# An fp32 mixture-of-experts trunk on one core: experts with more than 128 tokens computed with raw fp32 weights as the stationary operand

## The chip, the cores and the metric

The kernel runs on one core of a Trainium2 chip. The metric is the device time of one execution, in microseconds; it is taken over several executions, and one more execution is recorded by the hardware profiler. Five engines work side by side: TensorE (PE in the rows; PEld is its loading of stationary operands), VectorE (DVE), ScalarE (ACT), GpSimd (POOL) and SyncE (SP), which here issues the transfers from the device's memory (DMA). They meet through semaphores.

## What is computed

Two residual layers over 256 tokens of width 1024, all in float32, and a last RMS norm. The change touches the second layer's expert block alone, which takes some two thirds of the time:

```python
# t: 256 x 1024; w_gate, w_up: 8 x 1024 x 3584; w_down: 8 x 3584 x 1024
logits = (t @ w_router).astype(jnp.float32)
top_vals, top_idx = lax.top_k(logits, TOP_K)          # TOP_K = 2
gates = jax.nn.softmax(top_vals, axis=-1)
combine = jnp.sum(jax.nn.one_hot(top_idx, N_EXPERTS, dtype=jnp.float32) * gates[..., None], axis=1)
out = jnp.zeros_like(t)
for e in range(N_EXPERTS):                            # 8 experts
    out = out + combine[:, e:e + 1] * swiglu(t, w_gate[e], w_up[e], w_down[e])
# swiglu(h, g, u, d) = (silu(h @ g) * (h @ u)) @ d
```

The kernel computes an expert only for the tokens that chose it. How many these are is known only while it runs.

## The kernel before

**Weights.** Each expert's 44 MB come in 42 units (`JOB`) of 1 MB (128 x 2048 floats): 28 units of gate and up columns (`u < 4 * EC`: two units of gate and two of up for each of `EC` = 7 chunks of 512 hidden columns), then 14 units of the down matrix. SyncE loads them in a fixed order into six slots, `raw`; a load waits until its slot is free, which the semaphore `lo_done` tells. `gm(j, u)` numbers the units through the whole program. The plain float32 product is not used for the weights. Instead ScalarE rounds each unit to a reduced float type (`whi`, line 483, counted by `hi_done`), VectorE subtracts that from the raw unit (`wlo`, line 781, counted by `lo_done`), and TensorE multiplies with both parts. `whi` and `wlo` have three slots (`RING`), and both engines work three units ahead of TensorE, so `lo_done` frees a slot of `raw` some units before TensorE reaches that unit.

**Classes.** The tokens of an expert are gathered as columns, and so are their low parts. An expert's class `cls` counts how many of the limits 64, 128 and 192 its number of tokens exceeds. Class 0 packs the high and the low parts of up to 64 tokens into one stationary tile of 128 columns (the "folded" form), and adds the halves afterwards (lines 1677 and 1695). Class 1 takes high and low parts of up to 128 tokens as two tiles; class 2 adds a second folded tile, and class 3 two more full ones. For each unit `products` walks through these cases with nested tests of `cls` on TensorE. The stationary operand is a tile of 128 tokens, the moving one is 512 weight columns. Counted in matmuls a unit, class 0 has 8, class 1 has 12, class 2 has 20:

```python
for dst, a_hi, _, b_hi, _, first, _ in cells(0):
    pe.matmul(dst, a_hi, b_hi, start=first, stop=False)
with pe.If(cls > 0):
    ...                                   # low tokens x whi, second tile
pe.wait_ge(lo_done, g + 1)
for dst, a_hi, _, _, b_lo, _, final in cells(0):
    last = pe.matmul(dst, a_hi, b_lo, start=False, stop=final)
last.then_inc(pe_half, 1)
```

**Around the units.** After the gate's units `fold_gate` adds the halves of the folded tile; ScalarE applies silu, VectorE multiplies by the up result, and `turn_chunk` turns the chunk by 128 x 128 blocks so that tokens stand in columns again (`ea_hi`, `ea_lo`). At `u` = 1 `scatter(j)` multiplies the results of the expert before (`y_hi`, `y_lo`) by a matrix of zeros and ones (`put_r`) to bring them back to their tokens, 16 matmuls of 512 columns, and VectorE adds them to `x` with the gate's weight (`add_outputs`, line 1201). `turn_pick` at `u` = 7 turns the selection matrices. At `u` = 31 to 38 the eight calls of `gather(j + 1, r)` collect the tokens of the next expert into `g_hi` and `g_lo`. Experts 0 to 6 are the body of a loop on each engine (`each_expert`), expert 7 is written out behind it. The order on each engine is the order of the code.

## Time and profile before

| | |
|---|---|
| median of 3 executions | 1682.19 us (1681.84 to 1851.0) |
| the profiled execution | 1679.45 us, of which its span is 1677.6 us |
| PE busy | 1579.3 us, 94% of the span |
| VectorE busy | 1180.6 us, 70% |
| ScalarE busy | 1030.1 us, 61% |
| transfers | 425.84 MB, mean 254 GB/s |
| TensorE's granted clock, mean over the span | 0.974 of full speed |

How to read it: the span is the time from the first to the last instruction of the core. An engine's busy time is the time in which it executes something; the ends of matmuls are modelled, so a busy PE can overlap with its successor, and the time that one matmul really takes from the stream is the distance between two starts. A float32 matmul appears as two records of weight load and matmul, each of which passes the moving columns twice; a matmul of the reduced type appears as one record. "issue" is idle time in which an engine waited for nothing that the profile shows.

### The profile page before, as it was taken

What the parts mean: (1) busy time and instruction counts of PE and PEld (TensorE: products, weight loads), DVE (VectorE), ACT (ScalarE), POOL (GpSimd) and SP (SyncE); (2) the same over time, 40 slices, a digit from 0 to 9 for tenths busy, and PEclk for the clock granted to TensorE, in tenths of its full rate; (3) what the DMA queues carried; (4) which work ended last, traced back from release to release, by engine and by line L of the source; (5) the groups of instructions that cost most, each with busy time, mean ns of one, the idle gap of its engine ahead of it and who ended that gap; (6) DMA issues with size and microseconds to landing.
All of it is one profiled execution on the core that took longest, in us unless ns stands there. A gap on an engine that the chain in (4) does not pass through costs nothing.

```text
span 1677.6 us, 21509 instructions
## 1 busy us (share of the span) xinstructions
PE 1579.3 (94%) x7183; PEld 1251.7 (75%) x7184; DVE 1180.6 (70%) x971; ACT 1030.1 (61%) x959; POOL 29.4 (2%) x35
## 2 busy tenths in 40 slices
PE   8988999999798999999999999999999999988986
PEld 6866888878476787887677888888888777666764
DVE  4634645457977998878995555455554699998897
ACT  5455534346546887777884444444454589888784
POOL 0000000003300000000000000000000000000000
PEclk9979999999798999999999999999999999999998
DMA  9511555527054999999997566665665699999995
GB/s 343 185 51 50 176 178 185 183 83 251 1 175 140 376 405 384 363 333 316 385 401 264 195 204 202 196 198 199 202 202 198 226 372 405 387 391 400 365 381 202
DMA packets 184409, 425.84 MB, mean 254 GB/s; under 512 B 8197, under 2 KB 11445, under 8 KB 184279
## 3 DMA queue, kind: packets, MB, share of 16 engines
q1 hardware_dynamic: 184278, 423.86, 70.9%
q8 instruction: 112, 1.84, 0.4%
q14 instruction: 19, 0.15, 0.0%
HBM read 422.77 MB, written 1.06 MB: 253 GB/s over the span
## 4 chain that ended last, share of the span: by engine, by line
PE 70%; ACT 8%; issue 7%; DMA 7%; DVE 7%; DVEq 1%; ACTq 1%; SPq 0%
PE ps L1618 12%; PE ps L1633 12%; PE ps L1621 7%; PE ps L1260 6%; PE ps L1262 6%; PE ps L1261 6%; ACT whi L483 5%; PE ps L1630 5%; PE ps L1624 5%; DMA raw<-in_od_exp_down_dram 4%; DVE wlo L781 3%; PE ps L1695 2%; PE ps L1677 1%; DMA raw<-in_od_exp_gate_dram 1%; PE ps L1302 1%
## 5 line engine op out<-in xcount | busy, mean ns | idle before, releaser
L781 DVE TENSOR_TENSOR wlo<-raw,whi 128x2048 fp32r<-128x2048 f32 x399 | 909.6, 2291 | 380.7 <-ACT whi L483 377.6
L483 ACT CAST whi<-raw 128x2048 fp32r<-128x2048 f32 x399 | 762.0, 1912 | 433.5 <-PE ps L1633 239.8
L1618 PE MATMUL ps<-whi,g_hi 128*128 128x512 f32 x896 | 275.2, 429 | 23.2 <-ACT e_a L739 17.3
L1633 PE MATMUL ps<-wlo,g_hi 128*128 128x512 f32 x896 | 246.2, 396 | 6.2 <-issue 4.9
L1618 PEld LDWEIGHTS ps<-whi,g_hi 128*128 128x128 f32 x896 | 164.1, 190 | 87.9 <-issue 32.4
L1633 PEld LDWEIGHTS ps<-wlo,g_hi 128*128 128x128 f32 x896 | 168.4, 188 | 48.3 <-issue 5.6
L1618 PE MATMUL ps<-whi,ea_hi 128*128 128x512 f32 x448 | 123.7, 397 | 4.5 <-ACT e_a L739 4.5
L1633 PE MATMUL ps<-wlo,ea_hi 128*128 128x512 f32 x448 | 124.4, 399 | 3.1 <-DVE wlo L781 2.7
L1633 PEld LDWEIGHTS ps<-wlo,ea_hi 128*128 128x128 f32 x448 | 82.7, 188 | 29.2 <-DVE wlo L781 10.5
L1618 PEld LDWEIGHTS ps<-whi,ea_hi 128*128 128x128 f32 x448 | 79.4, 189 | 20.8 <-ACT whi L483 5.1
L1621 PE MATMUL ps<-whi,g_lo 128*128 128x512 f32 x336 | 92.1, 395 | 0.0
L1621 PEld LDWEIGHTS ps<-whi,g_lo 128*128 128x128 f32 x336 | 63.1, 188 | 15.3
L1262 PE MATMUL ps<-whi,f_lo 128*128 128x512 f32 (+1 forms) x192 | 72.8, 379 | 0.0
L1260 PE MATMUL ps<-whi,f_hi 128*128 128x512 f32 (+1 forms) x192 | 72.3, 376 | 0.0
L1261 PE MATMUL ps<-wlo,f_hi 128*128 128x512 f32 (+1 forms) x192 | 72.1, 375 | 0.0
L1624 PE MATMUL ps<-whi,g_hi 128*128 128x512 f32 x224 | 61.3, 395 | 0.0
L1630 PE MATMUL ps<-wlo,g_hi 128*128 128x512 f32 x224 | 61.3, 395 | 0.0
L1677 PE MATMUL ps<-e_raw,kept 128*128 128x512 f32 x98 | 52.5, 618 | 7.5 <-DVE x L1201 6.0
L1695 PEld LDWEIGHTS ps<-kept,e_a 128*128 128x128 f32 x392 | 50.3, 191 | 3.2
L1695 PE MATMUL ps<-kept,e_a 128*128 128x128 f32 x392 | 51.7, 275 | 0.0
L1260 PE MATMUL ps<-whi,e_hi 128*128 128x512 f32 x128 | 50.8, 397 | 0.5 <-DVE wlo L781 0.5
L1261 PE MATMUL ps<-wlo,e_hi 128*128 128x512 f32 x128 | 51.0, 399 | 0.0
(303 smaller groups left out, 2055.2 us busy)
## 6 DMA issues: line engine op xcount, KB each, us to landing
raw<-in_od_exp_gate_dram SPq DMA_DIRECT2D x112, 1024.0 KB, 7.3
raw<-in_od_exp_up_dram SPq DMA_DIRECT2D x112, 1024.0 KB, 7.3
raw<-in_od_exp_down_dram SPq DMA_DIRECT2D x112, 1024.0 KB, 9.3
raw<-in_ev_w_in_dram SPq DMA_DIRECT2D x12, 1024.0 KB, 11.3
raw<-in_ev_ffn_gate_dram SPq DMA_DIRECT2D x11, 1024.0 KB, 5.1
raw<-in_ev_ffn_up_dram SPq DMA_DIRECT2D x11, 1024.0 KB, 5.2
raw<-in_ev_ffn_down_dram SPq DMA_DIRECT2D x11, 1024.0 KB, 4.9
raw<-in_od_w_in_dram SPq DMA_DIRECT2D x10, 1024.0 KB, 5.1
```

Of the source, the lines that this page charges most:

```text
L483: act.copy(whi[:, r, :], raw[:, s, :]).then_inc(hi_done, 1)
L781: dve.tensor_tensor(wlo[:, r, :], raw[:, s, :], whi[:, r, :].bitcast(F32), ALU.subtract).then_inc(lo_done, 1)
L1260: pe.matmul(dst, a_hi, b_hi, start=start, stop=False)
L1261: pe.matmul(dst, a_hi, b_lo, start=False, stop=False)
L1262: return pe.matmul(dst, a_lo, b_hi, start=False, stop=stop)
L1618: pe.matmul(dst, a_hi, b_hi, start=first, stop=False)
L1621: pe.matmul(dst, a_lo, b_hi, start=False, stop=False)
L1624: pe.matmul(dst, a_hi, b_hi, start=first, stop=False)
L1630: pe.matmul(dst, a_hi, b_lo, start=False, stop=final)
L1633: last = pe.matmul(dst, a_hi, b_lo, start=False, stop=final)
L1677: pe.matmul(ps[:, 6, :], kept[:, K_FOLD:K_FOLD + P], e_raw[:], start=True, stop=True).then_inc(S["e_tr"], 1)
L1695: last = pe.matmul(ps[:, (0 if c == EC - 1 else 4) + t, i * P:(i + 1) * P], e_a[:, t, i * P:(i + 1) * P], kept[:, K_FOLD:K_FOLD + P], star ...
```

## The change

Experts of up to 128 tokens keep the way with `whi` and `wlo`. The limits of the classes become 64, 128 and 136 (`WIDE`), and TensorE, ScalarE and VectorE test once per expert whether `cls` is below 2. From 129 tokens on a second, whole pass is taken:

- TensorE takes the raw float32 unit from `raw` as the stationary operand, in 16 blocks of 128 x 128, and lets the gathered tokens (`g_w`, later `ea_w`, plain float32) move over them, 136 columns at a time. Above 136 tokens 16 more matmuls with the remaining 120 columns follow; they stand inside a test of `cls` in each unit. Results come out with hidden columns on partitions, so the folding and the turning of the chunks fall away; silu and product work on 1024 elements a partition at once.
- ScalarE and VectorE make no `whi` and `wlo` in such a pass. TensorE increments `lo_done` itself, with the first matmul of the next unit, and so frees the slot of `raw`. If the next expert has at most 128 tokens, both engines make the first three units' parts for it at the end of the pass.
- At its end the result stands turned; both engines copy it out (`y_w`), TensorE turns it back by 16 transposes (`wide_out`), and the split into `y_hi` and `y_lo` follows.
- `scatter` takes the class of the expert before (`was`): 8 matmuls for up to 128 tokens, 16 above. For classes 0 and 1 each unit has two written-out forms behind one test.
- The gathers copy only 128 columns into `g_hi` and `g_lo`, or all 256 into `g_w`.

The core of the diff:

```diff
+WIDE = P + 8
...
+                ea_w = sb("ea_w", [P, E_FF // P, SEQ], F32, tmp)
...
+            g_w = sb("g_w", [P, KD, SEQ], F32, moe)
...
-                if not last or u + RING < JOB:
-                    hi(gm(j, u + RING), (G_MOE + u + RING) % RAW, 16 * (JOB // RAW) * j + 16 * ((G_MOE + u + RING) // RAW + 1))
+                    high_out(0)
+                if u + RING < JOB:
+                    hi_of(j, u + RING)
+                elif not last:
+                    with act.If(nxt < 2):
+                        hi_of(j, u + RING)
...
+                for c in range(EC):
+                    act.wait_ge(pe_half, gm(j, 4 * c + 2))
+                    act.wait_ge(S["e_ufree"], EC * j + c)
+                    act.activation(e_a[:].rearrange("p t c -> p (t c)"), ps[:, 0:2, :].rearrange("p b c -> p (b c)"),
+                                   ACT.Silu).then_inc(S["e_silu"], 2)
+                    if c == 1:
+                        put_out(j)
+                if not last:
+                    for r in range(GATHERS):
+                        gathered(j + 1, r, nxt)
+                    for u in range(JOB, JOB + RING):
+                        with act.If(nxt < 2):
+                            hi_of(j, u)
+                act.wait_ge(pe_half, gm(j, JOB))
+                act.activation(y_w[:, 0:4, :].rearrange("p k s -> p (k s)"), ps[:, 4:6, :].rearrange("p b c -> p (b c)"),
+                               ACT.Copy, scale=0.5).then_inc(S["e_hi"], EC)
+                act.wait_ge(S["e_tr"], 2 * EC * j + EC)
+                high_out(1)
+                act.wait_ge(S["e_tr"], 2 * EC * j + 2 * EC)
+                high_out(0)
...
+            for i, most in enumerate((H, P, WIDE)):
+                last = dve.tensor_scalar(over_f[:, i, :], ps[:, 4, 0:N_EXP], float(most), None, ALU.is_gt)
...
+                    dve.wait_ge(pe_half, gm(j, 4 * c + 4))
+                    dve.wait_ge(S["e_silu"], 2 * EC * j + (2 * c + 2))
+                    dve.tensor_tensor(ea_w[:, 4 * c:4 * c + 4, :].rearrange("p k s -> p (k s)"),
+                                      ps[:, 2:4, :].rearrange("p b c -> p (b c)"),
+                                      e_a[:].rearrange("p t c -> p (t c)"), ALU.mult).then_inc(S["e_ufree"], 1)
+                    if c == 1 and not last:
+                        dve.wait_ge(S["pt_mm"], j + 1)
+                        make_pick(j + 1)
+                dve.wait_ge(pe_half, gm(j, JOB))
+                dve.tensor_scalar(y_w[:, 4:8, :].rearrange("p k s -> p (k s)"), ps[:, 6:8, :].rearrange("p b c -> p (b c)"),
+                                  0.5, None, ALU.mult).then_inc(S["e_lo"], EC)
+                if not last:
+                    with dve.If(nxt < 2):
+                        dve.wait_ge(lo_done, gm(j, JOB))
+                        lo_of(j, JOB)
+                low_out(j, 1)
+                low_out(j, 0)
+                if not last:
+                    for u in range(JOB + 1, JOB + RING):
+                        with dve.If(nxt < 2):
+                            lo_of(j, u)
...
+            def split_unit(j, u, folded):
+                g = gm(j, u)
+                if u < 4 * EC:
+                    c = u // 4
                     if u % 4 == 0 and c:
                         pe.wait_ge(S["e_silu"], 2 * EC * j + 2 * c)
                     if u % 4 == 2 and c:
                         pe.wait_ge(S["e_ufree"], EC * j + c)
...
+                pe.wait_ge(hi_done, g + 1)
+                for dst, a_hi, _, b_hi, _, first, _ in unit_cells(u):
+                    pe.matmul(dst, a_hi, b_hi, start=first, stop=False)
+                if not folded:
+                    for dst, _, a_lo, b_hi, _, _, _ in unit_cells(u):
+                        pe.matmul(dst, a_lo, b_hi, start=False, stop=False)
+                pe.wait_ge(lo_done, g + 1)
+                for dst, a_hi, _, _, b_lo, _, final in unit_cells(u):
+                    last = pe.matmul(dst, a_hi, b_lo, start=False, stop=final)
+                last.then_inc(pe_half, 1)
...
+            def wide_unit(j, u, cls, first):
+                s, r = (G_MOE + u) % RAW, (G_MOE + u) % RING
+                kn = 4 if u < 4 * EC else 2
+                parts = [whi[:, r, :].bitcast(F32), wlo[:, r, :].bitcast(F32)] if first and u < RING else [raw[:, s, :]]
+                blocks = 4 if u < 4 * EC else KD
...
+                def cells(cs):
+                    for i, part in enumerate(parts):
+                        for k in range(kn):
+                            for b in range(blocks):
+                                start = opens and i == 0 and k == 0 and b % 2 == 0 and cs.start == 0
+                                dst = ps[:, bank + b // 2, b % 2 * SEQ + cs.start:b % 2 * SEQ + cs.stop]
+                                yield dst, cols_view(part, kn)[:, k, b * P:(b + 1) * P], tokens(k, cs), start
+                def free_previous(ins):
+                    if u > (RING if first else 0):
+                        ins.then_inc(lo_done, 1)
+                c = u // 4
+                if u < 4 * EC:
+                    if u % 4 == 0 and c:
+                        pe.wait_ge(S["e_silu"], 2 * EC * j + 2 * c)
+                    if u % 4 == 2 and c:
+                        pe.wait_ge(S["e_ufree"], EC * j + c)
+                else:
+                    if u == 4 * EC:
+                        pe.wait_ge(S["e_silu"], 2 * EC * j + 2 * EC)
+                        pe.wait_ge(S["pt_ev"], j + 1)
+                    pe.wait_ge(S["e_ufree"], EC * j + ((u - 4 * EC) // 2 + 1 if u < GATHER_AT else EC))
+                if len(parts) == 1:
+                    pe.wait_ge(raw_in[s], slot_landed(j, u))
+                else:
+                    pe.wait_ge(lo_done, gm(j, u + 1))
+                todo = list(cells(slice(0, WIDE)))
+                for i, (dst, w_, a_, start) in enumerate(todo[:-1]):
+                    ins = pe.matmul(dst, w_, a_, start=start, stop=True, skip_group_check=True)
+                    if i == 0:
+                        free_previous(ins)
+                with pe.If(cls > 2):
+                    for dst, w_, a_, start in cells(slice(WIDE, SEQ)):
+                        pe.matmul(dst, w_, a_, start=start, stop=True, skip_group_check=True)
+                dst, w_, a_, start = todo[-1]
+                pe.matmul(dst, w_, a_, start=start, stop=True, skip_group_check=True).then_inc(pe_half, 1)
+            def wide_out(j):
+                pe.wait_ge(S["e_hi"], EC * (j + 1))
+                pe.wait_ge(S["e_lo"], EC * (j + 1))
+                for t in (1, 0):
+                    for b in range(KD):
+                        last = pe.transpose(ps[:, Y_BANK[t][b // 4], b % 4 * P:(b % 4 + 1) * P],
+                                            y_w[:, b, t * P:(t + 1) * P], ident)
+                        if t == 1 and b == 0:
+                            last.then_inc(lo_done, 1)
+                    last.then_inc(S["e_tr"], EC)
...
-            def scatter(j):
+            def scatter(j, was):
 
                 pe.wait_ge(S["y_lo_s"], j + 1)
                 for bank, t, h in SCATTER:
-                    hs = slice(h * C, (h + 1) * C)
-                    for n in range(2):
-                        pe.matmul(ps[:, bank, :], put_r[:, n, t, :], y_hi[n][:, hs], start=n == 0, stop=False)
-                        last = pe.matmul(ps[:, bank, :], put_r[:, n, t, :], y_lo[n][:, hs], start=False, stop=n == 1)
-                    last.then_inc(S["sc_mm"], 1)
+                    pe.matmul(ps[:, bank, :], put_r[:, 0, t, :], y_hi[0][:, h * C:(h + 1) * C], start=True, stop=False)
+                with pe.If(was > 1):
+                    for y in (y_hi[1], y_lo[1]):
+                        for bank, t, h in SCATTER:
+                            pe.matmul(ps[:, bank, :], put_r[:, 1, t, :], y[:, h * C:(h + 1) * C], start=False, stop=False)
+                for bank, t, h in SCATTER:
+                    pe.matmul(ps[:, bank, :], put_r[:, 0, t, :], y_lo[0][:, h * C:(h + 1) * C],
+                              start=False, stop=True).then_inc(S["sc_mm"], 1)
...
+            def around(j, u, was, last):
+                if u == LEAD - 1:
+                    scatter(j, was)
+                if u == 7:
+                    pe.wait_ge(S["sc_add"], 4 * j + 4)
+                    turn_pick()
...
             def expert(j, last):
-                cls, whole = class_of(pe, j), whole_of(pe, j)
-                for u in range(JOB):
-                    unit(j, u, cls)
...
+                cls, was = class_of(pe, j), class_of(pe, j - 1)
+                pe.wait_ge(S["ga_ev"], GATHERS * j + GATHERS)
+                with pe.If(cls < 2):
+                    for u in range(JOB):
+                        with pe.If(cls < 1):
+                            split_step(j, u, True)
+                        with pe.Else():
+                            split_step(j, u, False)
+                        around(j, u, was, last)
+                with pe.Else():
+                    for u in range(JOB):
+                        wide_step(j, u, cls)
+                        around(j, u, was, last)
```

The first place is a unit of weights on TensorE. `g_hi` and `g_lo` are the gathered tokens, `whi` and `wlo` the parts of the weights. Before, unit 0 of an expert (any class) reads:

```order
1733 L1618 MATMUL ps<-whi,g_hi 128x512 x4
1734 L1619 COMPARE_AND_BRANCH
1735 L1621 MATMUL ps<-whi,g_lo 128x512 x4
1736 L1622 COMPARE_AND_BRANCH
1737 L1624 MATMUL ps<-whi,g_hi 128x512 x4
1738 L1625 COMPARE_AND_BRANCH
1739 L1627 MATMUL ps<-whi,g_lo 128x512 x4
1740 L1625 UNCONDITIONAL_BRANCH
1741 L1630 MATMUL ps<-wlo,g_hi 128x512 x4
1742 L1622 UNCONDITIONAL_BRANCH
1743 L1633 MATMUL ps<-wlo,g_hi 128x512 x4
```

In the changed kernel, unit 3 of an expert in the second pass, in the loop, reads as follows. The first test asks whether this is expert 0 (its first units have their parts made before the class is known).

```order
2390 L1812 COMPARE_AND_BRANCH
2391 L1753 ISA
2392 L1758 MATMUL ps<-g_w,raw 128x136 x15
2393 L1761 COMPARE_AND_BRANCH
2394 L1763 MATMUL ps<-g_w,raw 128x120 x16
2395 L1761 UNCONDITIONAL_BRANCH
2396 L1765 MATMUL ps<-g_w,raw 128x136
2397 L1812 UNCONDITIONAL_BRANCH
```

Four groups of 4 matmuls by 512 columns and two more around nested tests have become 15 + 1 float32 matmuls by 136 columns around one test, whose 16 matmuls by 120 columns are jumped over up to 136 tokens. A row of the listing is one matmul of the program, so each of the float32 ones stands for two records of the profile.

The second place is `scatter`, on TensorE at `u` = 1. Before, its first rows of 16 are:

```order
1757 L1726 MATMUL ps<-ea_hi,put_r 128x512
1758 L1727 MATMUL ps<-ea_lo,put_r 128x512
1759 L1726 MATMUL ps<-ea_hi,put_r 128x512
1760 L1727 MATMUL ps<-ea_lo,put_r 128x512
1761 L1726 MATMUL ps<-ea_hi,put_r 128x512
```

Now it is:

```order
1752 L1834 MATMUL ps<-ea_hi,put_r 128x512 x4
1753 L1835 COMPARE_AND_BRANCH
1754 L1838 MATMUL ps<-ea_hi,put_r 128x512 x4
1755 L1838 MATMUL ps<-ea_lo,put_r 128x512 x4
1756 L1835 UNCONDITIONAL_BRANCH
1757 L1840 MATMUL ps<-ea_lo,put_r 128x512 x4
```

The eight matmuls of the second tile are behind a test, and every bank is finished only in the last four.

## Rows read from the trace of the kernel before

**Rows 1.** Page: engines' busy time; stretches by expert: us, busy time and count, clock, DMA share, GB/s

```profile
PE 1579.3 (94%) x7183; PEld 1251.7 (75%) x7184; DVE 1180.6 (70%) x971; ACT 1030.1 (61%) x959; POOL 29.4 (2%) x35
...
core 0: us, PE busy (x) PEld busy (x) DVE busy (x) ACT busy (x) POOL busy (x), PEclk, DMA share, GB/s
497.70:631.30 133.60, 124.43 (x585) 97.45 (x583) 119.16 (x126) 105.36 (x93) 0.00 (x0) 0.95 0.84 312
631.30:764.10 132.80, 131.41 (x606) 107.18 (x606) 110.53 (x70) 94.77 (x70) 0.00 (x0) 1.00 0.99 357
...
875.20:1098.30 223.10, 221.82 (x1012) 179.22 (x1012) 120.45 (x84) 105.69 (x91) 0.00 (x0) 1.00 0.65 218
1098.30:1319.90 221.60, 221.60 (x1012) 178.98 (x1011) 118.05 (x84) 104.87 (x93) 0.00 (x0) 1.00 0.61 200
1319.90:1430.80 110.90, 104.17 (x478) 81.50 (x476) 103.11 (x69) 94.95 (x78) 0.00 (x0) 0.98 0.97 358
1430.80:1544.80 114.00, 104.14 (x479) 80.66 (x478) 106.12 (x69) 96.78 (x76) 0.00 (x0) 1.00 1.04 393
```

**Rows 2.** Lines 1621 (class 1 up) and 1630 (class 2): duration ns, first and last start

```profile
L1621 PE MATMUL ps<-whi,g_lo x336: 392/394/403, 633.7 to 1244.4; 128*128 128x512 f32 x168
...
L1630 PE MATMUL ps<-wlo,g_hi x224: 392/394/399, 879.4 to 1246.2; 128*128 128x512 f32 x112
```

**Rows 3.** Timeline of PE, one unit of expert 4: start us, us, what

```profile
1121.35 1.10 PE L1618 MATMUL ps<-whi,g_hi 128*128 128x512 f32 x4
...
1125.09 1.09 PE L1633 MATMUL ps<-wlo,g_hi 128*128 128x512 f32 x4
1126.02 1.09 PE L1618 MATMUL ps<-whi,g_hi 128*128 128x512 f32 x4
```

**Rows 4.** Timelines of float32 matmuls: 64, 512 and 128 moving columns, and transposes

```profile
465.78 2.51 PE L1538 MATMUL ps<-oproj,poT 128*128 128x64 f32 x21
...
1130.68 0.60 PE L1689 MATMUL ps<-kept,e_a 128*128 128x128 f32 x4
1131.12 1.06 PE L1695 MATMUL ps<-kept,e_a 128*128 128x128 f32 x8
1131.93 1.18 PE L1618 MATMUL ps<-whi,g_hi 128*128 128x512 f32 x4
...
1136.69 1.02 PE L1677 MATMUL ps<-e_raw,kept 128*128 128x512 f32 x2
```

**Rows 5.** Timelines of PE: scatter's first matmul and what follows the last; one gather likewise

```profile
1107.48 0.40 PE L1726 MATMUL ps<-ea_hi,put_r 128*128 128x512 f32 x1
...
1111.14 1.10 PE L1618 MATMUL ps<-whi,g_hi 128*128 128x512 f32 x4
...
1267.41 0.28 PE L1607 MATMUL ps<-pick,h_hi 128*128 128x256 f32 x1
...
1268.35 1.09 PE L1618 MATMUL ps<-whi,ea_hi 128*128 128x512 f32 x4
```

**Rows 6.** Timeline of all engines, expert 4 to expert 5; in brackets the idle time

```profile
1319.70 1.10 PE L1618 MATMUL ps<-whi,g_hi 128*128 128x512 f32 x4
1319.90 1.08 ACT L726 CAST ea_hi<-ps 128x512 fp32r<-128x512 f32 x2 [2.76 <-PE ps L1633]
...
1321.57 1.09 PE L1618 MATMUL ps<-whi,g_hi 128*128 128x512 f32 x4
1322.70 1.28 DVE L1157 TENSOR_TENSOR ea_lo<-ps,ea_hi 128x512 fp32r<-128x512 f32 x2
1323.90 2.28 DVE L781 TENSOR_TENSOR wlo<-raw,whi 128x2048 fp32r<-128x2048 f32 x1
...
1331.61 2.72 DVE L1201 SCALAR_TENSOR_TENSOR x<-ps,comb,x 128x512 f32<-128x512 f32 x4
```

**Rows 7.** Timeline: PE's first unit of expert 3, and the second of expert 6

```profile
876.50 1.20 PE L1618 MATMUL ps<-whi,g_hi 128*128 128x512 f32 x4 [1.28 <-issue]
...
1436.14 1.20 PE L1633 MATMUL ps<-wlo,g_hi 128*128 128x512 f32 x4 [1.08 <-issue]
```

**Rows 8.** Waits of PE, experts 5 to 7: in total, times, longest

```profile
PE ps L1633 <- issue: 4.9, 2, 3.9
```

More of the change, by code:

```diff
@@ L754, in _ @@
             act.wait_ge(S["route"], 1)
+            cls0 = class_of(act, 0)
             for r in range(GATHERS):
[L756 removed]
+                gathered(0, r, cls0)
             def expert(j, last):
                 act.activation(std[:, NORMS, 0:1], eps[:], ACT.Silu)
[L760 to L762 removed]
+                cls, nxt = class_of(act, j), None if last else class_of(act, j + 1)
+                with act.If(cls < 2):
+                    for u in range(JOB):
+                        step(j, u, cls, nxt, last)
+                with act.Else():
+                    wide_pass(j, nxt, last)
@@ L1159, in step @@
-                    ins.then_inc(S["y_lo_s"], 1)
-                if not last or u + RING < JOB:
-                    lo(gm(j, u + RING), (G_MOE + u + RING) % RAW)
+                    low_out(j, 0)
+                if u + RING < JOB:
+                    lo_of(j, u + RING)
+                elif not last:
+                    with dve.If(nxt < 2):
+                        lo_of(j, u + RING)
                 if u % 4 == 1 and 4 < u <= 4 * EC + 1:
-                    b0 = 0 if c == EC else 4
                     blk = slice(4 * c - 4, 4 * c)
-                    turned = [ps[:, b0 + t, :].rearrange("p (k s) -> p k s", k=4) for t in range(2)]
-                    def high_ready():
+                    turned = ps[:, 0 if c == EC else 4, :].rearrange("p (k s) -> p k s", k=4)
+                    with dve.If(cls > 0):
@@ L1195, in step, with low_out, wide_pass @@
                     make_pick(j + 1)
+            def low_out(j, t):
+                for h in range(2):
+                    hs = slice(h * C, (h + 1) * C)
+                    dve.wait_ge(S["y_hi_s"], 2 * j + (1 if t else h + 1))
+                    last = dve.tensor_tensor(y_lo[t][:, hs], ps[:, Y_BANK[t][h], :], y_hi[t][:, hs].bitcast(F32),
+                                             ALU.subtract)
+                if t == 0:
+                    last.then_inc(S["y_lo_s"], 1)
+            def wide_pass(j, nxt, last):
+                for c in range(EC):
+                    if c == 0:
+                        add_outputs(j)
+                    dve.wait_ge(pe_half, gm(j, 4 * c + 4))
[14 more added lines that the diff above has]
+                low_out(j, 1)
+                low_out(j, 0)
+                if not last:
+                    for u in range(JOB + 1, JOB + RING):
+                        with dve.If(nxt < 2):
+                            lo_of(j, u)
             def add_outputs(j):
@@ L1208, in _ @@
             dve.memset(put_r[:].bitcast(F32), 0.0)
-            for part in (ea_hi, ea_lo):
-                last = dve.memset(part[:, 0:8, :].bitcast(F32), 0.0)
+            for part in y_hi + y_lo:
+                last = dve.memset(part.bitcast(F32), 0.0)
             last.then_inc(S["y_lo_s"], 1)
@@ L1226, in expert @@
             def expert(j, last):
-                cls = class_of(dve, j)
-                for u in range(JOB):
-                    step(j, u, cls, last)
+                cls, nxt = class_of(dve, j), None if last else class_of(dve, j + 1)
+                with dve.If(cls < 2):
+                    for u in range(JOB):
+                        step(j, u, cls, nxt, last)
+                with dve.Else():
+                    wide_pass(j, nxt, last)
             each_expert(dve, expert)
@@ L1669, in unit @@
-                products(g, cls, cells)
-            def fold_gate(j, c, whole):
-                with pe.If(whole < 1):
-                    pe.wait_ge(S["e_silu"], 2 * EC * j + (2 * c + 1))
-                    if c == 0:
-                        pe.wait_ge(S["sc_add"], 4 * j + 1)
-                    pe.matmul(ps[:, 6, :], kept[:, K_FOLD:K_FOLD + P], e_raw[:], start=True, stop=True).then_inc(S["e_tr"], 1)
-            def turn_chunk(j, c, cls):
+                    pe.wait_ge(S["e_lo"], EC * j + (EC - 1 if v == 0 else v // 2 + 1))
```

310 lines of the change are left out of this document (130 added, 180 removed).

## The prediction

> **What bounds the kernel now.** I read the page first, then the stretches by expert, then the timeline inside one expert, and at last the handovers. The page has TensorE at 94% of the span with VectorE at 70% and ScalarE at 61% [rows 1], so TensorE is the first suspect; but an average over experts of different classes says little. The stretches say more: an expert lasts 111 to 114 us where it has few tokens, 132.8 us for expert 1, and 223.1 and 221.6 us for experts 3 and 4 [rows 1]. In these two PE is busy all the time and the transfers run at 200 to 218 GB/s, against 393 in expert 6, where VectorE with 106.12 of 114 us is close behind. So the two long experts are bound by TensorE alone, and the short ones by several things at once. That experts 3 and 4, and no others, are of class 2 is seen from line 1630: its 224 matmuls on gate and up units (two experts of 28 units of 4) all start between 879.4 and 1246.2 us, while line 1621, which class 1 runs too, has 336 and starts with expert 1 [rows 2]. Counting the reference's own top-2 choices gives 129 and 130 tokens for them and 13 to 75 for the others. Both are therefore under the new limit of 136.
>
> **The long experts now.** From one unit's first matmul to the next is 1126.02 - 1121.35 = 4.67 us, 20 matmuls at 0.2335 [rows 3]. 42 units are 196.1 us. The rest of 221.6: seven folds of 0.86 (two records whose starts are 1.02 - 0.59 = 0.43 apart) are 6.0; seven turnings of 1131.93 - 1130.68 = 1.25 are 8.8 [rows 4]; scatter is 1111.14 - 1107.48 = 3.66, and a gather of eight matmuls 0.94, one of four half that, 5.6 for all eight [rows 5]; turning the selection takes about 1. The sum is 221.2: nothing else is on the path.
>
> **The long experts then.** A unit has 16 float32 matmuls, 32 pairs of weight load and matmul, each passing 136 columns twice. No row has 136 columns. Bounds from both sides: 21 pairs by 64 columns take 2.51 us to the last one's end, (2.51 - 0.27)/20 = 0.112 each; 8 pairs by 128 columns (1.06 - 0.275)/7 = 0.112 as well; a pair by 512 columns 0.43 [rows 4]. So there is a floor of 0.112 that does not depend on the columns up to 128, and 0.43/1024 = 0.42 ns for a passed column above it. 272 passed columns are 0.114. A reduced matmul of 256 columns takes 0.94/8 = 0.118 [rows 5], 0.011 more than its columns. I take 0.116, with 0.112 and 0.119 as ends.
> 42 x 32 x 0.116 = 155.9 us. The Trainium skill (TensorE: Matmul & The Clock Gate, LDWEIGHTS) has a weight load last its columns divided by 1.2 GHz, 107 ns for 128, and the floor in the rows agrees; by it alone the units would be 143 us.
> Folds and turnings go. Gathers (5.6) and the selection (1) stay. Scatter is 1.8 in expert 3, whose predecessor is small, and 3.7 in expert 4. New at the end: both engines copy 1024 columns (two copies of 512 last 1.08 on ScalarE, 1.28 on VectorE [rows 6]), on the path because TensorE waits for them, then 16 transposes at (0.60 - 0.27)/3 = 0.11 [rows 4], 1.8: together 3.1. Silu (two banks, about 1.1) and product (1.3) each have two units of 3.7 us as cover, and a unit's transfer of 2.7 us at 393 GB/s fits in 3.7 too; should these covers go, each chunk would cost up to 1.3. That makes 155.9 + 6.6 + 1.8 + 3.1 = 167.4 and 169.3 us.
>
> **Code that is jumped over.** TensorE now jumps over the whole small form at the start of a long expert, and over the long form at the end of a small one; inside, four units of the loop's body have a second form for expert 0. Rows show what a jump back to the loop's start costs now: PE idles 1.28 us before expert 3 with "issue" as the reason, and another 1.08 in the second unit of expert 6 [rows 7], with 3.9 as the longest such wait [rows 8]. I put 3 us on each long expert (0 to 8) and 1 us on each of five ends of small ones (0 to 3.9), where VectorE's own delay at `add_outputs` hides part.
>
> **The handover to expert 5.** Now `whi` and `wlo` of its first three units are ready when expert 4 ends at 1319.9, and VectorE is at `add_outputs` 11.7 us later [rows 6]. In the changed kernel VectorE does after the end: copy 1.3, a wait for the first transpose about 2, one `wlo` 2.3, four lows of results 2.6, two more `wlo` 4.6, and two of its own ahead of `add_outputs` 4.6: 17.4. The fold of unit 2 waits for that. 5.7 us later, of which little is won back, as VectorE is busy 103 of 111 us in expert 5 [rows 1]: I take +5 (0 to 8). VectorE loses nothing at the change to expert 3, whose units need no parts.
>
> **Small gains.** Scatter's 8 matmuls less are 1.8 us in expert 1, which is bound by PE (131.41 of 132.80 busy [rows 1]). In the small experts the fold of unit 2 waits for VectorE's order of work, so nearly nothing is won; with ScalarE's narrower copies and the end I take 3 in all.
>
> **The sum.** Expert 3: 223.1 - 167.4 - 3 = 52.7; expert 4: 221.6 - 169.3 - 3 = 49.3. 1679.45 (the profiled execution) - 102.0 + 5 + 5 - 3 = 1584.5. The median of the runs is 2.7 above the profiled execution, so 1587.
>
> **Rivals.**
> A. *The jump inside every unit.* Each unit of a long expert now jumps over 16 float32 matmuls. Against a stall: a class-0 unit jumps over 16 matmuls as well, and comes 1321.57 - 1319.70 = 1.87 us after its predecessor, just 8 x 0.2335 [rows 6]. For it: 16 float32 matmuls are 32 pairs, twice the code, the stream before the jump has pairs of 0.116 and not 0.2335, which gives the sequencer half the time ahead, and waits of up to 3.9 us for "issue" exist [rows 8]. A stall of 0.5 us a unit adds 84 x 0.5 = 42: about 1629. From 0.8 us a unit on the time is within 2% of before.
> The Trainium skill (Runtime: NRT & Kernel Launch, Instruction fetch mechanics) says that a taken branch whose target is outside the fetched window must wait for a transfer of that page. The row on class 0 shows no such wait at its distance, and the waits behind the loop's jump may be it.
> B. *The weight loads are not hidden (slower).* If in a long run of float32 matmuls the load of the next block starts only when the matmul ends, a pair is 0.112 + 0.114 = 0.226. The long experts would take 1344 x 0.11 = 148 us more each: 1587 + 296 = 1883. It decides from 0.156 a pair on: (221.6 - 11.7)/1344. Against it stand 21 and 8 pairs in a row at 0.112 [rows 4]; for it only that these runs are short.
> The Trainium skill (TensorE: Matmul & The Clock Gate, What overlaps and what doesn't) has weight loads overlap running matmuls only where their row groups differ, which here they do not. The rows disagree: 0.112 has no room for both one after the other.
> C. *More than 136 tokens as the chip counts them.* Then the 16 matmuls by 120 columns run too, 32 x 0.112 = 3.6 us a unit, 150 us an expert: about 1887. A count off by 7 is not likely.
> D. *The handover grows.* If TensorE's late freeing of slots leaves expert 5 and its followers short of data, which now come at up to 393 GB/s [rows 1], they lose what the ring held ahead, three units of 2.7 us, and again after expert 5: about 1587 + 16 = 1603. For it: now three parts and up to six raw units stand ready at a handover, then five. Against it: expert 5 has 358 GB/s, under the 393 reached later.
>
> **Numbers.** The sum holds with 0.72 (its own ends: 0.112 a pair, -11, and no cost for jumps and handover, -16, give 1560; 0.119, +8, and the dear ends, +10, +3 and +14, give 1622, not all at once). D has 0.10, A 0.11, B 0.04, C and a low clock in the long runs together 0.03. The range 1560 to 1620 takes in D and the cheaper part of A. 2% of the median is 34 us, about what a measurement of this kernel can tell from no change: faster (below 1648) 0.90, the dear part of A within 2% 0.04, slower 0.06.
>
> **What would show it.** Each long expert at about 170 us, with PE busy nearly throughout and full clock; pairs of line 1758 (`ps<-g_w,raw`) with starts 0.116 apart, 15 matmuls (30 pairs) in 3.5 us; unit after unit every 3.7 us without idle at line 1765 (else A); 16 transposes behind an idle of about 1.3 at the end; transfers at some 260 GB/s in these experts; waits of 1 to 5 us for "issue" at the experts' starts; `add_outputs` of expert 5 about 17 us after expert 4's last unit. Wrong would be: pairs of 0.15 and more (B), line 1763 executed (C), small experts longer by more than 2 us each (the jumps), or idle PE in expert 5 that waits for transfers (D).

## The result, and the profile after

| | before | after |
|---|---|---|
| median | 1683.2 us (4 executions) | 1632.07 us (1630.06 to 1634.27, 4 executions) |
| ratio | | 0.970 (0.968 to 0.972) |
| the profiled execution, its span | 1679.45, 1677.6 us | 1634.27, 1632.5 us |

One of the four executions of the kernel before took 1851.0 us, in a slower state that the ratio leaves out.

The change wins 51 us. The forecast was 1587 us, a win of 95, with 1560 to 1620 as the range: the sign is right, and the time is 45 us above the forecast and 12 above the range.

The page of the changed kernel has these lines; the last two are the groups of matmuls with which a unit starts in a small expert and in a long one (time in all, mean ns, idle time before).

```profile
PE 1473.9 (90%) x7971; PEld 1232.6 (76%) x7972; DVE 974.1 (60%) x827; ACT 843.5 (52%) x821; POOL 29.1 (2%) x35
...
PE 67%; issue 10%; ACT 8%; DVE 7%; DMA 5%; DVEq 1%; ACTq 0%; SPq 0%
...
L1705 PE MATMUL ps<-whi,g_hi 128*128 128x512 f32 x672 | 212.2, 439 | 55.3 <-issue 39.4
L1758 PE MATMUL ps<-g_w,raw 128*128 128x136 f32 x1680 | 209.6, 284 | 25.4 <-issue 25.4
```

TensorE is still the engine of the chain, but "issue", idle time without a releaser, holds 10% of it, 7% in the page of before. It stands ahead of both kinds of matmul. The stretches by expert, with the columns of [rows 1], from expert 1 on (the first three rows answer to experts 1, 2 and 3):

```profile
634.40:778.80 144.40, 131.05 (x597) 106.53 (x596) 110.18 (x68) 93.23 (x70) 0.00 (x0) 0.95 0.91 326
778.80:893.10 114.30, 103.19 (x471) 80.95 (x470) 102.73 (x65) 91.85 (x74) 0.00 (x0) 0.97 0.97 362
893.10:1074.70 181.60, 167.16 (x1408) 166.34 (x1408) 13.64 (x17) 14.15 (x20) 0.00 (x0) 0.96 0.73 253
1074.70:1258.30 183.60, 171.13 (x1432) 169.92 (x1432) 16.06 (x20) 19.09 (x25) 0.00 (x0) 0.96 0.71 242
1258.30:1374.50 116.20, 106.84 (x494) 83.89 (x494) 108.62 (x70) 94.83 (x79) 0.00 (x0) 0.99 0.98 365
1374.50:1496.20 121.70, 102.85 (x471) 81.02 (x470) 106.08 (x67) 95.05 (x77) 0.00 (x0) 0.94 0.97 365
1496.20:1615.60 119.40, 102.69 (x423) 77.33 (x422) 102.34 (x62) 87.37 (x66) 0.00 (x0) 0.94 0.93 348
```

The two long experts went from 223.1 and 221.6 us to 181.6 and 183.6. Expert 1, which should have gained, went from 132.8 to 144.4, and expert 6 from 114.0 to 121.7 [rows 1]. Experts 2 and 7 took 111.1 and 115.1 us in the same view of the kernel before. Where TensorE stood idle at the experts' starts, the timeline says (of each group the start, the length, and in brackets the idle time ahead of it):

```profile
647.79 2.07 PE L1705 MATMUL ps<-whi,g_hi 128*128 128x512 f32 x4 [13.35 <-issue]
...
905.68 6.10 PE L1758 MATMUL ps<-g_w,raw 128*128 128x136 f32 x30 [12.59 <-issue]
...
1387.73 2.07 PE L1705 MATMUL ps<-whi,g_hi 128*128 128x512 f32 x4 [13.22 <-issue]
```

Before expert 3 the same place had 1.28 us [rows 7]. Expert 4 waits another 11.01, expert 7 6.35, expert 2 4.73, and the `scatter` behind expert 7 3.36. What fills this time stands in the records of TensorE's sequencer. These are its branches between experts 0 and 1 (count, shortest, median and longest in ns, first and last start): the end of the last unit's test, then the loop's jump back.

```profile
L1867 PEldq COMPARE_BRANCH  x3: 228/242/6192, 633.3 to 647.8; - x3
...
L468 PEldq COMPARE_BRANCH  x1: 5793/5793/5793, 639.6 to 639.6; - x1
```

A branch of 6.19 us and one of 5.79 follow each other: together 12 of the 13.35 us in which nothing new reaches the matrix. Line 1867's longest branch is the jump from the end of the folded form over the rest of the small pass and over the whole long pass. Expert 2 leaves the same way (6.22, then 4.70 for the jump back), and so does expert 5 (6.24 and 5.82). Expert 3 leaves by 1.72 for the jump back, 5.47 for the test that leads into the long pass (line 1865) and 3.51 for the test inside its first unit (line 1812).

### The profile page after: what moved, and what is told of

It is laid out like the page before. It is cut to its first block, busy times and chain, and to the rows that moved or that the text cites. A ratio compares the mean times of both kernels' runs of the same rounds, so it can differ in the third digit from the quotient of the medians.

```text
span 1632.5 us, 22292 instructions
## 1 busy us (share of the span) xinstructions
PE 1473.9 (90%) x7971; PEld 1232.6 (76%) x7972; DVE 974.1 (60%) x827; ACT 843.5 (52%) x821; POOL 29.1 (2%) x35
## 4 chain that ended last, share of the span: by engine, by line
PE 67%; issue 10%; ACT 8%; DVE 7%; DMA 5%; DVEq 1%; ACTq 0%; SPq 0%
PE ps L1758 18%; PE ps L1705 8%; PE ps L1711 8%; PE ps L1316 7%; PE ps L1318 7%; PE ps L1317 7%; ACT whi L489 6%; DVE wlo L829 4%; DMA raw<-in_od_exp_down_dram 3%; DMA raw<-in_od_exp_gate_dram 2%; PE ps L1708 2%; PE ps L1796 1%; PE ps L1358 1%; DVE cv L1062 1%; PE ps L1765 1%
## 5 line engine op out<-in xcount | busy, mean ns | idle before, releaser
L829 DVE TENSOR_TENSOR wlo<-raw,whi 128x2048 fp32r<-128x2048 f32 x315 | 717.2, 2292 | 227.4 <-ACT whi L489 222.4
L489 ACT CAST whi<-raw 128x2048 fp32r<-128x2048 f32 x315 | 601.2, 1911 | 302.9 <-PE ps L1318 169.6
L1705 PE MATMUL ps<-whi,g_hi 128*128 128x512 f32 x672 | 212.2, 439 | 55.3 <-issue 39.4
L1758 PE MATMUL ps<-g_w,raw 128*128 128x136 f32 x1680 | 209.6, 284 | 25.4 <-issue 25.4
L1758 PEld LDWEIGHTS ps<-g_w,raw 128*128 128x128 f32 x1680 | 204.1, 194 | 26.6 <-issue 26.4
L1705 PEld LDWEIGHTS ps<-whi,g_hi 128*128 128x128 f32 x672 | 126.0, 196 | 106.9 <-issue 60.4
L1711 PE MATMUL ps<-wlo,g_hi 128*128 128x512 f32 x672 | 187.0, 400 | 2.7 <-DVE wlo L829 2.7
L1711 PEld LDWEIGHTS ps<-wlo,g_hi 128*128 128x128 f32 x672 | 128.7, 192 | 35.1 <-DVE wlo L829 3.5
L780 ACT ACTIVATE e_a<-ps 128x1024 f32<-128x1024 f32 x14 | 14.3, 1024 | 199.1 <-PE ps L1765 199.1
L1758 PE MATMUL ps<-ea_w,raw 128*128 128x136 f32 x840 | 101.9, 279 | 0.0
L1758 PEld LDWEIGHTS ps<-ea_w,raw 128*128 128x128 f32 x840 | 99.4, 190 | 0.0
```

What stands on the lines that cost most here:

```text
L489: act.copy(whi[:, r, :], raw[:, s, :]).then_inc(hi_done, 1)
L829: dve.tensor_tensor(wlo[:, r, :], raw[:, s, :], whi[:, r, :].bitcast(F32), ALU.subtract).then_inc(lo_done, 1)
L1758: ins = pe.matmul(dst, w_, a_, start=start, stop=True, skip_group_check=True)
```

## The experiments

Where the two theories stood: that the lost time is a wait at each long jump of TensorE's code, of a size that does not depend on how much is jumped over; against it, that it comes from the amount of code that is passed per unit, from the new end of the long pass (`wide_out`), or from the other engines.

### Tests in every unit instead of once per expert

```diff
-                with pe.If(cls < 2):
-                    for u in range(JOB):
+                for u in range(JOB):
+                    with pe.If(cls < 2):
                         with pe.If(cls < 1):
                             split_step(j, u, True)
                         with pe.Else():
                             split_step(j, u, False)
-                        around(j, u, was, last)
-                with pe.Else():
-                    for u in range(JOB):
+                    with pe.Else():
                         wide_step(j, u, cls)
-                        around(j, u, was, last)
+                    around(j, u, was, last)
```

> TensorE executes the same matmuls in the same order as the changed kernel, but tests the class in every unit again, so that no jump is longer than one unit's code (before: one whole pass). Theory (the time was lost where TensorE jumps out of the code that it has already fetched, 11 to 21 us at seven experts' starts): PE's issue waits of 13.4, 12.6 us and so on shrink to the 1.3 us of before, 1632 us becomes 1575 to 1590, each expert of the second pass lasts about 169 us. Rival 1 (the amount of code is what costs: a small expert's unit now has some 7 to 10 KB of code to pass in 2.5 us): small experts get longer, issue waits spread over all units, 1640 us or more. Rival 2 (the waits at the starts come from a semaphore or the class's load, not from the jump): no change, 1632.

Measured: 1861.8 us, 1.106 (1.101 to 1.112) of the kernel before. The waits of PE (in all, times, longest):

```profile
PE ps L1705 <- issue: 117.0, 60, 8.3
PE ps L1705 <- ACT whi L489: 58.8, 30, 3.0
PE ps L1758 <- issue: 19.4, 11, 8.1
```

The forecast of 1575 to 1590 us is missed by far, and what its rival 1 had said came: longer small experts, and waits spread over their units. There are 60 waits of 2 us on the mean, ahead of small units, which last 2 us themselves and cannot cover them, and the experts' starts still have up to 8.3; ScalarE then falls behind as well. The branches at a small unit's end (line 1867) take up to 6.05 us. They pass the 32 float32 matmuls of the unit's long form, in class 0 the class-1 form too, and that is enough to stall, while the jump over 16 inside a long unit was not. The long experts keep 181.7 and 182.6 us. Testing once per expert is the better place; what each jump costs this run doesn't tell.

### Without the part above 136 tokens

In each long unit the test of `cls > 2` and its 16 matmuls are gone. No expert here has as many tokens.

```diff
-                with pe.If(cls > 2):
-                    for dst, w_, a_, start in cells(slice(WIDE, SEQ)):
-                        pe.matmul(dst, w_, a_, start=start, stop=True, skip_group_check=True)
```

> The changed kernel without the 16 matmuls of 120 columns behind the test in each unit; leaves out the columns of tokens beyond 136, of which these inputs have none. The code of the second pass is halved, the number of whole-pass jumps stays. Theory (a jump out of the fetched code costs a fixed 3 to 6 us, whatever it skips): the two waits of about 13 us at small experts' starts stay, only the stalls inside the first units of the long experts (3.5, 3.1, 2.9 us) shrink: 1618 to 1628. Rival (cost goes with the length of the code jumped over): the waits before experts 1, 2, 6 and 7 halve too, 1600 to 1610. In both the units stay at 3.71 us if the test inside a unit costs nothing; if it did, they would fall below 3.7.

Measured: 1634.0 us, 0.972 (0.969 to 0.975), the same as the changed kernel, with half the long pass's code gone; the expectation had 1618 to 1628, its rival 1600 to 1610. From the last unit's end to the end of expert 1's first unit it is still 18.3 us (17.93 in the changed kernel, 4.40 before). A unit takes 3.7 us in both. Two things follow: the test inside the long units is free (rival A), and the price of the jump is not its length. The waits inside the first long units did shrink (at line 1758 from 25.4 us in 4 waits to 22.4 in 2), but others grew: 6.33 us ahead of expert 2 for 4.73, and 6.91 and 2.90 in expert 7's first units for 6.35.

### A block that is never run behind each expert, in the kernel before

First with a test that the compiler saw through (`cls > 3`), with 1344 and with 128 matmuls:

```diff
+                with pe.If(cls > 3):
+                    for n in range(1344):
+                        pe.matmul(ps[:, 0, 0:P], kept[:, K_FOLD:K_FOLD + P], kept[:, K_FOLD:K_FOLD + P],
+                                  start=True, stop=True)
```

> The kernel before, with 1344 float32 matmuls behind a test that is never true, at the end of each expert on TensorE: nothing more is executed than one jump per expert, as long as the one over the second pass. Theory: the jump finds no fetched code and the jump back to the loop's start then finds none either, 6 to 13 us at each of seven starts: 1683 becomes 1725 to 1775. Rival (the waits are those of the new pass, not of a jump): 1683, nothing changes.

> As e3, with 128 matmuls instead of 1344, a tenth of the code. Theory of a fixed cost: if 128 matmuls already reach beyond the fetched code, about the same as e3; if they do not, 1683 to 1690. Rival of a cost by length: a tenth of what e3 costs.

Measured: 1683.5 us (1.001, 0.999 to 1.003) and 1681.2 us (0.999, 0.997 to 1.001). The block stands in neither program, since the class is declared to be 3 at most: both are the kernel before, and say only how closely two programs of the same content agree. Then with a test that it can't see through, on a value declared up to 99, with 1344 and with 96 matmuls:

```diff
+                never = pe.value_load(cls_i[0:1, bass.ds(j, 1)], min_val=0, max_val=99)
+                with pe.If(never > 50):
+                    for n in range(96):
```

> The kernel before, with 1344 float32 matmuls behind a test at each expert's end on TensorE that is never true, now a test of a value that the compiler cannot bound (in e3 and e4 it had left such a block out, since the class is at most 3). Theory: one jump of that length costs about 6 us, and the jump back to the loop's start then finds no code either, 5.8 instead of 0.4: PE waits 5 to 13 us for issue at each of seven starts, 1680 becomes 1720 to 1765. Rival: 1680, then the waits are not the jumps'.

> As e6 with 96 matmuls, a fourteenth of the code. Theory of a fixed cost once the target is outside the fetched blocks: as e6 if the fetched code ahead is less than these 384 instructions, or 3 us per jump. Rival of a cost by length: 1683 to 1685, a fourteenth of e6's. If the code ahead is longer: 1681.

Measured: 1752.1 us (1.042, 1.039 to 1.046) with 1344, and 1748.1 us (1.040, 1.036 to 1.044) with 96. The waits of PE and the two branches at each expert's end, with 96 (1754 is the jump over the block, 462 the loop's jump back):

```profile
PE ps L1618 <- issue: 75.7, 7, 13.7
...
L1754 PEldq COMPARE_BRANCH  x1: 6360/6360/6360, 775.6 to 775.6; - x1
...
L462 PEldq COMPARE_BRANCH  x1: 5986/5986/5986, 782.1 to 782.1; - x1
```

This is the price in the kernel before, without any other part of the change; what comes with the test is the load of its value, 0.6 us of TensorE's sequencer. It is (1748.1 - 1680.2)/7 = 9.7 us for each of the loop's seven passes with 96 matmuls, and 10.3 with 14 times as many (the eighth test, behind expert 7, is in these). And it is two branches for one that was added: line 462 took 89 to 455 ns in the kernel before and takes 5.8 now (median of seven in both runs).

That these branches wait for code is seen from the queue that moves instructions. Its packets (16384 bytes each), MB and share are these, before, with 96 and with 1344 matmuls:

```profile
q8 instruction: 112, 1.84, 0.4%
...
q8 instruction: 127, 2.08, 0.5%
...
q8 instruction: 128, 2.10, 0.5%
```

These are 15 and 16 transfers more for 14 long branches more (eight over the block, six back), whatever stands in the block. In the changed kernel the two branches between experts 0 and 1 have one such transfer each, started at 636.94 and 642.89.

The loop's jump back carries a hint, issued at the start of the body (`BRANCH_PREFETCH_HINT`). In the kernel before it takes 0.46 us at most. Right behind another long branch it takes 4 to 6 in these two runs and 3.2 to 5.8 in the changed kernel. It is not enough, though, that a long branch comes anywhere between the hint and the jump back: expert 4 of the changed kernel has one of 5.47 at its start (line 1865), behind the hint, and its jump back costs little:

```profile
L468 PEldq COMPARE_BRANCH  x1: 566/566/566, 1261.4 to 1261.4; - x1
```

How the hint is lost is therefore not shown, and no run takes the hint alone away.

### The long pass's code first

```diff
-                with pe.If(cls < 2):
+                with pe.If(cls > 1):
+                    for u in range(JOB):
+                        wide_step(j, u, cls)
+                        around(j, u, was, last)
+                with pe.Else():
                     for u in range(JOB):
```

> The changed kernel with the two passes in the other order on TensorE: the code of the long pass stands first, that of the small one behind it, next to the loop's end. The same matmuls are executed. Theory (each jump out of the fetched code costs 3 to 6 us, the one back to the loop's start only where another long jump stands between its hint and it): a small expert now has one long jump instead of two, a long one two instead of one. The small experts' starts fall from 13 us of issue to about 7, the long ones' stay at 11 to 13 or grow; 1632 becomes 1600 to 1620. Rival (the order does not matter, the waits come from elsewhere, such as the class's load or the matmuls' own queue): 1632.

> As e5, and in wide_out the two waits in a row are apart: the first four transposes wait for ScalarE's half, the fifth for VectorE's, so that each instruction carries one. Theory (a second wait in a row stops TensorE's sequencer, which then reaches the loop's end only when the transposes start): the sequencer runs ahead and the jumps start some 2 to 3 us earlier at the end of each long expert, 2 to 6 us less than e5. Rival: nothing, the sequencer ran ahead anyway.

The second has the same order, and `wide_out` waits for VectorE's half of the copy only ahead of the fifth transpose:

```diff
-                pe.wait_ge(S["e_lo"], EC * (j + 1))
                 for t in (1, 0):
                     for b in range(KD):
+                        if t == 1 and b == KD // 2:
+                            pe.wait_ge(S["e_lo"], EC * (j + 1))
```

Measured: 1637.1 us (0.975, 0.972 to 0.978) and 1637.4 us (0.975, 0.972 to 0.978), where the order alone had been expected to bring it to 1600 to 1620. The branches of the first say why:

```profile
L1865 PEldq COMPARE_BRANCH  x10: 80/3943/6272, 524.9 to 1497.9; - x10
...
L468 PEldq COMPARE_BRANCH  x7: 76/3304/5697, 637.6 to 1496.4; - x7
```

The small experts' jump over the long pass has moved from their end to their start (line 1865), and the long experts now have one at their end. The jump back still takes 3.1 to 5.7 us behind five of six experts, behind small ones too, where no long branch stands right ahead of it. The split wait takes 0.3 us of idle from one `wide_out` and none from the other, where ScalarE's half is the late one.

### Two jumps back, each with its own hint

What the runs above ask for: no pass jumps over the other. Each ends with its own jump to the loop's start, and its hint is issued at the start of that pass. Whichever pass an expert of the loop takes, it is one entry and one jump back:

```diff
+                pe.br_lt(cls, 2, on_true="pe_small", on_false="pe_long")
+            for name, one in (("pe_small", small_pass), ("pe_long", long_pass)):
+                with nc.body(name, valid_engines=only):
+                    back = pe.mark_branch_hint_location()
+                    one(j, cls, was, False)
+                    nc.regs_alu(count, count, 1, op=mybir.AluOpType.add)
+                    pe.br_lt(count, LAST, on_true="pe_next_expert", on_false=name + "_out").branch_hint(back)
```

> The changed kernel, with the experts' loop on TensorE written so that each of the two passes ends with a jump of its own back to the loop's start, and each such jump is announced by a prefetch hint at its pass's start. A small expert then makes no long jump but the announced one, a long expert one to its pass and the announced one. The same matmuls are executed. Theory (a long jump without a hint costs 3 to 6 us, and takes the hint of the loop's jump with it): the waits for issue at the starts of experts 1, 2 and 6 fall from 13 us and the like to the 1.3 us of before, experts 3 and 4 keep one jump of 5 to 6 us; 1632 becomes 1590 to 1605. Rival (the hint does not last over a pass with tests in each unit, or the waits have another cause): above 1625.

Measured: 1602.8 us (1598.6 to 1607.5), 0.953 (0.950 to 0.955): 29 us under the changed kernel, within the 1590 to 1605 that was expected, and the fastest that computes all that the reference does. Its jump back between experts 0 and 1, the start of expert 1, and the stretches of experts 1, 3 and 6:

```profile
L1889 PEldq COMPARE_BRANCH  x1: 443/443/443, 630.8 to 630.8; - x1
...
633.60 1.20 PE L1705 MATMUL ps<-whi,g_hi 128*128 128x512 f32 x4 [1.80 <-issue]
...
631.80:763.20 131.40, 129.60 (x597) 105.72 (x598) 110.55 (x68) 93.18 (x71) 0.00 (x0) 1.00 0.99 362
...
874.30:1053.30 179.00, 168.49 (x1409) 167.58 (x1408) 13.63 (x17) 14.15 (x20) 0.00 (x0) 0.97 0.77 257
...
1352.10:1464.60 112.50, 103.80 (x470) 81.15 (x470) 105.12 (x67) 93.83 (x77) 0.00 (x0) 0.97 1.04 391
```

0.44 us where 6.19 + 5.79 stood, and 1.80 of idle for 13.35. Expert 1 is back from 144.4 to 131.4, under the 132.8 of before; expert 6 from 121.7 to 112.5, under 114.0. The long experts win 2.6 and 0.2 only: expert 3's test inside the first unit (line 1812) takes 5.66 where it took 0.41, and at expert 4 the three branches are 2.39, 4.73 and 3.29. Expert 7, written out behind the loop, still waits 6.80 at its start, behind a branch of 6.25. Waits for issue are still 21.2 + 11.7 us in all. The run removes the jump over the long pass and moves the hint in one step; how the 29 us divide between the two is not told apart.

The last run adds the split wait and the leaving out of the part above 136 tokens:

> As e9, and the two waits in a row of wide_out apart as in e8, and the 16 matmuls of 120 columns behind the test in each unit left out as in e2 (the columns of tokens beyond 136, of which these inputs have none). Theory: with the loop's jump announced, what is left at the start of the long experts is the jump to the pass and the code of its first units (3.5 and 3.1 us waits at their tests), of which the shorter code takes 2 to 4 us each, and the earlier sequencer 1 to 3 us at experts 4 and 5: 4 to 12 us less than e9. Rival (these were hidden, as e2 against the changed kernel suggests): the same as e9.

Measured: 1598.3 us (1595.4 to 1601.9), 0.951 (0.948 to 0.953). The intervals of the two overlap, so the 4.5 us are no result, though they lie in the 4 to 12 that were expected. The long experts are 173.6 and 179.7 us against 179.0 and 183.4, in the direction that was expected.

## Why the prediction missed

**What bounds the kernel** was read rightly. The long experts were bound by TensorE alone, and got shorter by 41.5 and 38.0 us.

**The price of a pair**, 0.116 us, was the term on which most hung, and it held. The last matmul of a unit (the first row is the same one a unit earlier; both are expert 4's):

```profile
1254.18 0.40 PE L1765 MATMUL ps<-ea_w,raw 128*128 128x136 f32 x2
...
1257.88 0.40 PE L1765 MATMUL ps<-ea_w,raw 128*128 128x136 f32 x2
```

1257.88 - 1254.18 = 3.70 us a unit, where 32 x 0.116 = 3.71 had been said. The weight loads are hidden, so rival B falls for long runs of float32 matmuls too. The Trainium skill (TensorE: Matmul & The Clock Gate, What overlaps and what doesn't) has a load overlap a running matmul only where their row groups differ; here they are the same, and the 0.116 us measured for both is half of the 0.226 that B had for one after the other. C did not happen either, line 1763 has no record.

**The new end of the long pass** was put at 3.1 us:

```profile
1074.76 1.02 ACT L791 ACTIVATE ea_w<-ps 128x1024 f32<-128x1024 f32 x1 [10.81 <-PE ps L1765]
1074.78 1.23 DVE L1236 TENSOR_SCALAR ea_w<-ps 128x1024 f32<-128x1024 f32 x1 [56.36 <-PE ps L1765]
...
1076.15 1.94 PE L1773 MATMUL ps<-kept,ea_w 128*128 128x128 f32 x16 [1.49 <-DVE ea_w L1236]
```

Idle 1.49 and 1.94 of transposes are 3.4 behind expert 3. Behind expert 4 they are 2.91 and 2.83, since ScalarE first rounds a unit for expert 5: a wait of 1.4 us that the prediction did not have (the 0.9 of longer transposes are not explained).

**The handover to expert 5** was sized rightly and counted twice. `add_outputs` starts 17.6 us after expert 4's last unit at 1258.28 (17.4 forecast), and expert 5's stretch is 5.3 us longer (5 forecast). But that stretch holds the new end of expert 4 as well, which the sum had as another 3.1:

```profile
1264.10 1.84 PE L1705 MATMUL ps<-whi,g_hi 128*128 128x512 f32 x4
...
1275.88 2.73 DVE L1254 SCALAR_TENSOR_TENSOR x<-ps,comb,x 128x512 f32<-128x512 f32 x4
```

TensorE starts expert 5 at 1264.10, 5.8 us after the last unit, and is through at 1374.51, 110.4 later; before, these were 1319.70 and 1430.84, 111.1. The late `add_outputs` runs beneath the late start and does not come on top of it.

**The step that failed is the one headed "Code that is jumped over".** It put 3 us on each long expert (0 to 8) and 1 us on each of five ends of small ones (0 to 3.9), 11 in all. The sum over the stretches shows where the rest went. Experts 3 to 5 were forecast at 170.4 + 172.3 + 115.9 = 458.6 us and take 481.4: 22.8 more. Of these 17.6 are the waits of 12.59 and 11.01 at two starts that had been put at 3 each, and 5.4 are what follows such a wait, the low clock told below. The rest, ends that are 2.9 longer and waits of 1.8 inside expert 3, is made up for by the handover that was counted twice. The small experts, with the stretch ahead of them, were forecast at +1 x 5 - 3 = 2 us over before and are at +29.1: +11.6 in expert 1, +7.7 in 6, +4.3 in 7, +3.2 in 2, the rest +2.3. 22.8 + 27.1 = 49.9, within rounding the distance from 1584.5 to the profiled 1634.3. Counted as waits: ahead of experts 1 to 7 and of the last `scatter` TensorE idles for issue for 64.6 us, and for 6.5 in the kernel before, 58 more where the step had 11.

Three parts of the step were wrong. The price: 3.9 us, the longest wait "for issue" in [rows 8], was taken as the dear end, but no row of the kernel before had a long jump without a hint in it, so nothing there bounded it. The runs with the never-run block measured it at 6.3 us. The count: one jump was counted at each border, and there are two or three, because the loop's own jump back right behind a long branch is slow as well. And the clock was left out. The Trainium skill (Runtime: NRT & Kernel Launch, Instruction fetch mechanics) says that a taken branch whose target is outside the fetched window waits for a transfer of that page. The trace agrees: the branches of 6.19 and 5.79 us between experts 0 and 1 have one instruction transfer each. The prediction gave this wait a price only for the short jumps inside the units, where it does not bite: line 1761 ran 84 times.

```profile
L1761 PEldq COMPARE_BRANCH  x84: 214/223/444, 908.6 to 1255.8; - x84
```

So rival A had the mechanism right and the place wrong. Its sum, 1629 us for 0.5 us a unit, is near the measured time by chance alone. D did not happen: in expert 5's stretch TensorE waits for no transfer, and ScalarE for none longer than 0.8 us. Where expert 6 lost time, it was a jump.

**The small gains** of 3 us were covered by the jumps. With the two hinted jumps back, expert 1 takes 131.4 and expert 6 112.5 us, 1.4 and 1.5 below before; expert 2 has its 111.1 of before.

## What to carry to other kernels

Count the jumps of each engine at a border, not the instructions in them: on TensorE a jump past 96 matmuls here cost as much as one past 1344, some 6 us, and the loop's own jump back right behind it cost as much again. Where a loop gets a second, long body, let each body end with its own jump back and its own hint; that gave 29 us, where the forecast had been missed by 45. And where the trace of before has no row of an operation's kind, its longest wait of the same name is no upper bound.

## What the runs showed of the chip

- A wait for code is followed by a low clock. Three stretches of the changed kernel around expert 4's start: the wait, the first unit's matmuls, and a stretch later on.

```profile
1078.00:1089.00 11.00, 0.09 (x1) 0.00 (x0) 2.49 (x4) 2.79 (x5) 0.00 (x0) 0.65 0.30 97
1089.10:1092.50 3.40, 3.40 (x15) 3.40 (x16) 0.00 (x0) 0.00 (x0) 0.00 (x0) 0.50 0.02 5
1096.00:1130.00 34.00, 34.00 (x279) 33.32 (x279) 6.23 (x10) 2.64 (x3) 0.00 (x0) 1.00 0.69 233
```

  TensorE had idled 11 us; the granted clock is 0.50 (1.2 GHz) in the first unit, whose first 30 pairs take 6.55 us instead of the 3.64 that they take at full clock: 2.9 us more. Behind the 12.59 us ahead of expert 3 the same 30 pairs take 6.10, 2.5 more.
- TensorE's jump back with its hint takes 0.44 us in the kernel before, and 5.8 (median) right behind another long branch.
- A long branch brings one 16 KB transfer on the instruction queue, whether it passes 96 matmuls or 1344.
- In every version with whole passes expert 4's entry into the long pass keeps a branch of 3 to 6 us, now at one line and now at the next. Expert 3's has none over 0.5 us in the run without the part above 136 tokens and 5.66 in the one with two jumps back. Why that is so, and whether a hint for the entry would help, stays open.
